# Reordering the own-token chunks and the x transposes inside each SSM group of a hybrid block

### What does this kernel compute?

```python
proj = h @ w_in
z, xbc, dt_raw, q, kv, att_g, mix_g = jnp.split(proj, SPLIT_POINTS, axis=-1)
xbc = jax.nn.silu(causal_dwconv(xbc, conv_w, conv_b))
xs, bm, cm = jnp.split(xbc, [D_INNER, D_INNER + SSM_GROUPS * SSM_STATE], axis=-1)
...
y = ssd_chunked(xs, dt, a, bm, cm) + d_skip.reshape(SSM_GROUPS, SSM_HPG)[..., None] * xs
y = y.reshape(bsz, s, D_INNER).astype(x.dtype) * jax.nn.silu(z)
...
y_ssm = y @ w_ssm_branch
...
mixed = (g_ssm * y_ssm + g_att * y_att).astype(x.dtype)
```

### What does the change do?

In each group the first own chunk moves behind the second x unit, beside the second own chunk; the branch chunks follow directly. The third and the fourth own chunk stand together behind the C unit and the second x transposes. The own tokens' transposes (formerly `x_turn(g, 2)`) go with the first two tiles into columns 384 to 512 of bank 3, so there are two calls of `x_turn` per group where there were three, and `cb` waits until ScalarE has copied them out. In the last group both own chunks come ahead of `x_turn(7, 0)`, and `x_turn(7, 1)` follows two branch chunks. The waits on `xs_turned` count two a group where they counted three.

```diff
-        order += [i + 2, i + 1, i + 7, i + 3] + branches(g, 0) + [i, i + 4, i + 5, i + 6] + branches(g, 1)
+        order += [i + 2, i + 7, i + 1, i + 3] + branches(g, 0) + [i, i + 4, i + 5, i + 6] + branches(g, 1)
@@ ScalarE
             def xo_copy(g):
-                act.wait_ge(xs_turned, 3 * g + 3)
+                act.wait_ge(xs_turned, 2 * g + 1)
                 if g:
                     act.wait_ge(y_done, g)
                     act.wait_ge(xd_ready, g)
+                A(xo[0:OWN, :], bank[3][0:OWN, 3 * P:4 * P], ACT.Copy).then_inc(xo_ready, 1)
+                act.wait_ge(xs_turned, 2 * g + 2)
+                act.wait_ge(xw_ready, 2 * g + 2)
                 A(xo[OWN:P, :], bank[2][OWN:P, 3 * P:4 * P], ACT.Copy).then_inc(xo_ready, 1)
-                A(xo[0:OWN, :], bank[2][0:OWN, 0:P], ACT.Copy).then_inc(xo_ready, 1)
@@ TensorE, x_turn
-                    pe.wait_ge(xw_ready, 2 * g + n)
-                for t in ((0, 1), (2, 3), ())[n]:
+                    pe.wait_ge(xw_ready, 2 * g + 1)
+                for t in (2 * n, 2 * n + 1):
...
-                if n == 2:
-
-                    mm = T.transpose(bank[2][0:OWN, 0:P], grp[:, 0, FIRST:S], ident)
+                if n == 0:
+
+                    mm = T.transpose(bank[3][0:OWN, 3 * P:4 * P], grp[:, 0, FIRST:S], ident)
@@ cb
-                else:
-                    pe.wait_ge(pcT_ready, 2)
+                pe.wait_ge(xo_ready, 2 * g + 1)
@@ the loop over groups
                     pe.wait_ge(v_ready, NT)
-                own_between(i + 1, 1 + g, 0)
                 if 1 <= g <= 4:
                     turn(2 * g - 1)
...
+                own_between(i + 1, 1 + g, 0)
                 own_between(i + 3, 1 + g, 1)
+                branches(g, 0)
                 if g < 4:
                     scores(2 * g)
...
                 if g:
                     y_part(g - 1)
-                branches(g, 0)
                 if g == 7:
                     last_units(i, p + 2, i + 4, p + 3)
-                else:
-                    unit(i, p + 2)
-                if 0 < g < 7:
+                    own_between(i + 5, 1 + g, 2)
+                    own_between(i + 6, 1 + g, 3)
+                    break
+                unit(i, p + 2)
+                if g:
                     x_turn(g, 0)
                 if g < 4:
                     turn(2 * g)
                 if g == 0:
                     cp_turns()
-                if g < 7:
-                    unit_c(i + 4, p + 3)
+                unit_c(i + 4, p + 3)
+                if g:
+                    x_turn(g, 1)
                 own_between(i + 5, 1 + g, 2)
-                if g == 7:
-                    x_turn(7, 0)
-                if g < 7:
-                    x_turn(g, 1 if g else 0)
                 own_between(i + 6, 1 + g, 3)
-                if g == 7:
-                    x_turn(7, 1)
+                branches(g, 1)
+                if g == 0:
+                    x_turn(0, 0)
                 if g < 4:
                     scores(2 * g + 1)
+                    outputs(2 * g)
                 if g == 0:
                     x_turn(0, 1)
-                branches(g, 1)
-                if g < 4:
-                    outputs(2 * g)
-                if g < 7:
-                    x_turn(g, 2)
@@ behind the loop
+            x_turn(7, 0)
             ssm_chunks(6, 8)
+            x_turn(7, 1)
             cb(GROUPS - 1)
-            x_turn(GROUPS - 1, 2)
             ssm_chunks(8, 9)
```

More of the change, by code:

```diff
@@ L727, in conv @@
                 if g:
-                    act.wait_ge(*(xs_turned, 3 * g) if n < 2 else (cb_done, g))
+                    act.wait_ge(*(xs_turned, 2 * g) if n < 2 else (cb_done, g))
                 A(grp[:, j, :], acc(p)[:], ACT.Identity, scale=vec[:, V_CW + 96 + tile:V_CW + 97 + tile],
@@ L1171, in x_scaled @@
             def x_scaled(g, n):
-                dve.wait_ge(xs_turned, 3 * g + n + 1)
+                dve.wait_ge(xs_turned, 2 * g + n + 1)
                 if g:
```

### Where does the old version spend its time?

The page is one execution under the profiler, slowest core; times in us unless marked ns, Lnnn a source line. Parts: engine busy times, 40 slices in busy tenths (PEclk is TensorE's granted clock), DMA queues, the critical chain, the costliest instruction groups (busy, mean ns, idle before and its releaser), DMA issues.

```text
span 464.3 us, 7483 instructions; the slowest of 8 cores (458.4 to 464.3 us)
## 1 busy us (share of the span) xinstructions
PE 453.5 (98%) x3016; PEld 335.4 (72%) x3016; DVE 246.8 (53%) x477; ACT 176.6 (38%) x314; POOL 11.3 (2%) x25
## 2 busy tenths in 40 slices
PE   8999999999999999999999999999999999999985
PEld 8877777888877777777786777777767765666642
DVE  0678673753478668478577666563567442111000
ACT  4744631555535436344444434342435131000001
POOL 0320000000000000000000000000000000000000
PEclk9999999999999999999999999999999999999998
DMA  7999936654865225225334599997885699999992
GB/s 212 275 292 337 319 107 218 182 181 149 229 212 172 101 92 181 92 101 172 121 107 141 161 289 321 339 301 241 222 258 175 199 311 336 345 326 320 342 348 83
DMA packets 30273, 103.41 MB, mean 223 GB/s; under 512 B 3408, under 2 KB 5232, under 8 KB 30240
## 3 DMA queue, kind: packets, MB, share of 16 engines
q1 hardware_dynamic: 28352, 101.45, 68.1%
q0 software_dynamic: 384, 0.78, 1.1%
q10 hardware_dynamic: 1504, 0.72, 0.7%
HBM read 102.67 MB, written 0.26 MB: 222 GB/s over the span
## 4 chain that ended last, share of the span: by engine, by line
PE 88%; DMA 5%; DVE 3%; issue 2%; ACT 1%; DVEq 0%; ACTq 0%
PE bank L1465 23%; PE bank L1412 21%; PE bank L1415 10%; PE bank L1489 7%; DMA raw<-in_weights 4%; PE bank L1494 3%; PE bank L1522 2%; PE bank L1694 2%; PE bank L1642 2%; PE bank L1665 2%; PE bank L1505 2%; PE bank L1622 2%; PE bank L1682 2%; PE bank L1629 1%; PE bank L1427 1%
## 5 line engine op out<-in xcount | busy, mean ns | idle before, releaser
L1412 PE MATMUL bank<-h_both,whi 128*128 128x512 f32 x432 | 105.7, 397 | 0.0
L1412 PEld LDWEIGHTS bank<-h_both,whi 128*128 128x128 f32 x432 | 79.3, 188 | 19.2 <-issue 1.9
L1134 DVE SCALAR_TENSOR_TENSOR grp<-bank,vec,grp 128x511 f32<-128x511 f32 (+2 forms) x72 | 53.8, 748 | 60.8 <-ACT grp L729 59.1
L898 DVE TENSOR_TENSOR raw_low<-raw,whi 128x1024 fp32r<-128x1024 f32 x53 | 64.3, 1218 | 28.2 <-ACT whi L600 28.1
L600 ACT ACTIVATE whi<-raw 128x1024 fp32r<-128x1024 f32 x53 | 55.7, 1054 | 30.2 <-PE bank L1494 26.9
L1415 PE MATMUL bank<-h_both,raw_low 128*128 128x512 f32 x216 | 53.5, 390 | 0.0
L1415 PEld LDWEIGHTS bank<-h_both,raw_low 128*128 128x128 f32 x216 | 40.5, 188 | 8.6
L729 ACT ACTIVATE grp<-bank,vec 128x512 f32<-128x512 f32 x24 | 18.7, 778 | 69.2 <-issue 37.7
L1465 PE MATMUL bank<-raw,h_own 128*64 128x256 f32 x320 | 43.4, 392 | 0.0
L1489 PE MATMUL bank<-whi,h_both 128*128 128x512 f32 x128 | 31.8, 401 | 0.0
L1465 PE MATMUL bank<-raw,uf 128*64 128x256 f32 x256 | 30.0, 383 | 1.7 <-DMA raw<-in_weights 1.7
(11 more groups left out here) (269 smaller groups left out, 538.5 us busy)
## 6 DMA issues: line engine op xcount, KB each, us to landing
raw<-in_weights SPq DMA_DIRECT2D x188, 512.0 KB, 9.9
x_all<-in_x SPq DMA_DIRECT2D x4, 512.0 KB, 8.0
raw<-in_weights SPq DMA_DIRECT2D x2, 256.0 KB, 16.2
cst<-in_consts POOLq DMA_DIRECT2D x1, 278.0 KB, 9.5
mask<-in_consts POOLq DMA_DIRECT2D x1, 256.0 KB, 10.3
g_final<-in_g_final ACTq DMA_DIRECT2D x2, 128.0 KB, 11.5
x_own<-in_x ACTq DMA_DIRECT2D x2, 128.0 KB, 7.0
w<-in_w POOLq DMA_DIRECT2D x1, 192.0 KB, 12.1
```

Of the source, the lines that this page charges most:

```text
L898: V.tensor_tensor(w_lo[:], arrival(UNITS[n])[0][:], w_hi[:].bitcast(F32), ALU.subtract).then_inc(wlo_ready, 1)
L1134: ins = V.scalar_tensor_tensor(grp[:, j, back:S], acc(p)[:, 0:S - back], vec[:, tap:tap + 1], grp[:, j, back:S], ALU.mult, ALU.add)
L1412: T.matmul(acc(p)[:], w_hi[:, k * P:(k + 1) * P], part[:, k, :], start=(k == 0 and n == 0), stop=False)
```

### How fast was the old version?

| | before |
|---|---|
| median of 3 executions | 465.68 us (465.07 to 466.13) |
| the profiled execution: its own time / span of its slowest core | 466.17 us / 464.3 us |
| spans of the eight cores | 458.4 to 464.3 us |
| mean granted TensorE clock, per core | 0.996 to 0.999 of full speed |
| TensorE matmuls (PE) busy | 453.5 us, 98% of the span, 3016 matmuls |
| VectorE (DVE) busy | 246.8 us, 53% |
| ScalarE (ACT) busy | 176.6 us, 38% |
| PE in the chain that ended last | 88% |

### What was expected?

TensorE was taken to bound the group stage. One narrow run fewer per group (0.15 us times 8, 1.2 us) plus 0.1 us in the last group gave 1.3 us less, 464.4 us, range 463.0 to 466.0.

### Did it help?

Faster: a run takes 0.82% less time than it did.

The change makes the kernel faster: 461.03 us against 465.14 us (medians of 6 executions each), ratio 0.9918 with a 95% interval of 0.9902 to 0.9934. The ratios of the experiments further on leave out one execution each of three kernels, some 50 us longer, and one of the kernel before, 22 us longer, in which some cores showed a lower granted clock.

A forecast was written before the change was run, and what follows sets the result against it.

The forecast's parts named there:

- TensorE bounds the group stage: In the group stage TensorE's blocks follow without a gap, so the change acts through seams between blocks of different weight shape.
- A run of narrow (64-wide) blocks of its own: On TensorE, leaving narrow blocks costs 0.10 us and entering up to 0.23 us; estimated 0.15 to 0.3 us per run.
- Net one run fewer in each group: 0.15 us times 8: Pairing own chunks removes two narrow runs per group, the moved own transpose adds one; 1.2 us less over eight groups.
- The only wait there that the change can touch is 0.4 us in the last group: In the group stage, the change can touch no TensorE wait except 0.4 us in the last group.
- In the last group the wait of 0.4 us: In the last group this wait should go, but VectorE's later work may make `cb` wait; counted as 0.1 us gained.
- No new wait elsewhere: A 1.9 us C unit lies between x transposes, and ScalarE has a whole unit's time to copy before `cb`.
- The way to slower: Own transpose, weight load exposed on both sides, costs 0.45 us a group, pairs save 0.25; 467.3 us, slower chance 0.09.

### Why the prediction missed

The main cause of the 3.8 us is the regrouping of the own chunks (the blocks with 128x64 weights for the core's own tokens) and the branch chunks, which have the same weight shape. It is measured in TensorE's time in the group stage (from the first unit of group 0 to the last three branch chunks in a row): 262.77 us before the change, 258.37 us after. With the chunks regrouped and the own tokens' transpose left where it was, seven of the eight groups gained 4.10 us; with the transpose moved and the chunks left, the stage lost 0.59 us. What the regrouping removes are changes of weight shape between neighbouring blocks, called seams here. That was tested from two more sides: putting the branch chunks back behind `y_part`, one change more in each of three groups, cost 0.53 us, and removing one more change in each of four groups, by moving the attention's outputs between two own chunks, gained another 0.73 us in those groups.

Point by point:

- TensorE bounds the group stage, and the change acts through the seams between blocks of different weight shape: right.
- A run of narrow (64-wide) blocks of its own costs 0.15 to 0.3 us: right. Two such runs fewer gave 0.46 to 0.57 us in groups 1 to 3, some 0.25 us each. But the sum took the price from the low end, 0.15 us.
- "Net one run fewer in each group: 0.15 us times 8", 1.2 of the 1.3 us that were forecast: this is the step that failed. The own transpose, one matmul with 128x64 weights now between 128x128 ones, was counted as a new run, which took back half of the gain. It cost only 0.05 to 0.12 us a group more than in its old place (0.07 to 0.16 us with the chunks regrouped), so the net was 0.39 to 0.41 us in groups 1 to 3 instead of 0.15 us.

The starts of TensorE's weight loads show what the own transpose is to its neighbours. Group 4, core 5, before the change:

```profile
276.21 1.65 PEld L1465 LDWEIGHTS bank<-raw,of 128*64 128x64 f32 x16
278.25 0.11 PEld L1668 LDWEIGHTS bank<-cst,grp 128*64 128x64 f32 x1 [0.39 <-issue]
278.25 3.51 PEld L1412 LDWEIGHTS bank<-h_both,whi 128*128 128x128 f32 x16
```

and after:

```profile
269.98 0.11 PEld L1670 LDWEIGHTS bank<-cst,grp 128*64 128x64 f32 x1
270.09 0.97 PEld L1425 LDWEIGHTS bank<-h_both,whi 128*128 128x128 f32 x8
...
272.48 1.49 PEld L1467 LDWEIGHTS bank<-raw,h_own 128*64 128x64 f32 x16 [0.17 <-issue]
274.05 1.66 PEld L1467 LDWEIGHTS bank<-raw,of 128*64 128x64 f32 x16
276.09 3.50 PEld L1414 LDWEIGHTS bank<-h_both,whi 128*128 128x128 f32 x16 [0.38 <-issue]
```

Where branch chunks follow own chunks, of the same shape, their first load begins at 274.05, 0.21 us ahead of their first matmul (274.26). At the seams into the own chunks (272.48) and into the next unit (276.09) the load begins with the block's first matmul, after 0.17 and 0.38 us without a load. The own transpose in its new place has no such seam: its load begins 0.11 us ahead of its matmul (270.09) and the C unit's load follows at once. So it is in groups 1 to 6; in groups 0 and 7 only the block behind it, which is not a 128x128 one, has a seam. In its old place, behind narrow blocks, it did have one ahead of it (0.39 us without a load), and when it leaves, the next unit has that seam instead (0.38 us). So its move made no new run of narrow blocks and removed none, and two runs fewer stayed two. Why a transpose with 128x64 weights takes its place among wide blocks in this way is not shown.

The other terms:

- Left out altogether: the branch chunks. They moved from behind `y_part`, whose last matmuls have 64x64 weights, to the own chunks, whose shape they share. That is 0.53 us of the stage, and why groups 5 and 6 gained 0.66 and 0.68 us.
- "The only wait there that the change can touch is 0.4 us in the last group": wrong. Group 0, priced like the others, gained 0.97 us, and 0.38 us of it lies at another wait of TensorE, 0.2 us by the trace before, in `cp_turns` for a result of VectorE:

```profile
PE bank L1610 <- DVE cs L1127: 0.2, 1, 0.2
```

The first own chunk stood ahead of the compressed scores, so these now begin about a microsecond earlier against the rest, and the wait went; from the probabilities' transposes to the C unit the group takes 1.66 us instead of 2.04 us. With the chunks alone regrouped the wait went too, and with the transpose alone moved it stayed. But with the chunks alone group 0 gained nothing in the end, since the own transpose, left in its old place, waited 0.78 us for VectorE to read bank 2. There the two parts of the change need each other.
- In the last group the wait of 0.4 us for VectorE's scaled x should go, and `cb` might wait: both happened. But the new waits, 0.5 us at `cb` and 0.3 us at `y_part`, are some 0.4 us longer than the old one, where a gain of 0.1 us had been counted; that group's gain of 0.43 us comes from the seams in spite of them.
- No new wait elsewhere in the group stage: right in the trace of core 5.
- The way to slower asked for 0.45 us a group for the own transpose, a price that no row showed. It cost at most 0.16 us.

Together, in the stage: chunks -4.10 us in groups 1 to 7, the own transpose +0.67 us there, group 0 -0.97 us: -4.40 us. The kernel's time fell a little less or as much (3.1 to 4.6 us).

What the chip does at a seam was not isolated, beyond the late start of the weight load. The Trainium skill, page TensorEngine Tiling (Array Packing), section Tiling Modes, states that a change of the tiling mode drains TensorE, other than a change of the tile within a mode. The traces agree in part: each regrouping of chunks or outputs that left fewer changes gave time, a block of the same shape in between cost none, and the weight loads start late at those seams. But the own transpose between wide blocks shows no such seam, so the weight shape alone does not decide; and no run here shows whether a block with 128x64 weights is in a tiling mode of its own.

### What carries over to other kernels?

Where TensorE is full and its blocks are short, list its blocks with their weight shapes in program order and count the changes of shape: around own chunks, branch chunks and outputs each change fewer was worth 0.12 to 0.21 us here, and independent narrow blocks could be lined up for nothing. Check in the trace whether a seam is one: at these seams the next block's weight load begins with its first matmul and not ahead of it, mostly after 0.17 us or more without a load. Price each seam from the distance between starts, by what precedes and what follows, and do it for every block the change moves, not only for those in its name. A buffer that another engine must read first, as bank 2 here, limits where a block can go: the own transpose pays 0.05 to 0.16 us a group for its new place, and without it group 0 would have waited 0.78 us.

### What was unexpected of the hardware?

- The price of a block depends on its neighbours: the sixteen matmuls of the attention's outputs took 1.02 us between blocks of other weight shapes and 0.87 us between own chunks.
- One transpose with 128x64 weights between wide blocks delays the next block by 0.11 us, about as much as one of the wide transposes ahead of it takes, and its weight load starts ahead of it as theirs do; behind narrow blocks the same transpose had 0.39 us without a weight load ahead of it.
- TensorE's stage of 258 us repeated to 0.02 us over the eight cores of one execution, while whole spans differed by 7.4 us.
